# Even and odd projections of a two-layer step: rotations beside their tiles, 14 fp32 weight tiles, gate tiles moved

## What was changed

Query tiles: the rotation of tile t is issued two tiles later, inside the stream, in place of after all eight; the turning of the queries and the spread of the first are put inside tiles 8 and 9. Even projection: in each of the seven rounds, the second and sixth tile are computed from unsplit weights; ScalarE multiplies the raw weights by the norm's gain into `wgain` (sixteen 128-column operations), VectorE only counts, and TensorE makes 16 fp32 products with `x` itself. Odd layer: six tiles (q, k, v of head 0) run ahead of the loop; beside head h run q and k of head h+1, the gates of head h, then v of head h+1; head 7's two gate tiles run beside its own first two stages, and the gate's activation moves from stage 0 to stage 6.

```diff
+WHOLE = (1, 5)
...
+SLOT = ((1, Z_Q), (1, Z_Q + 1), (1, Z_K), (1, Z_K + 1), (0, Z_G), (0, Z_G + 1), (1, Z_V), (1, Z_V + 1))
...
+            wgain = sb("wgain", [P, SLOTS, UNIT], F32, part)
...
+                if p is O_IN:
+                    for i in range(ZQKV // 2):
+                        load_pair(p, i)
+                    with sp.Fori(0, HEADS - 1) as h:
+                        for n, (ahead, z) in enumerate(SLOT[::2]):
+                            load_pair(p, h * (ZH // 2) + (ZQKV // 2 + n), h * ZH + (ZH * ahead + z))
+                    load_pair(p, ZO // 2 - 1, ZO - 2)
+                    continue
...
+                        if whole:
+                            ins = mm(bank, wgain[:, 4 * j + k, c], x[:, kt, :], start=first, stop=last)
+                            continue
...
+                    if k in between:
+                        between[k]()
...
-            def rope(first, turn0):
-                for half in range(2):
-                    for t in range(4):
-                        n = turn0 + 4 * half + t
-                        if half:
-                            pe.wait_ge(RV.sem, RV.at("sin", n - 4))
-                        mm(m[t][0:32, 0:TOK], perm[:, :], ze[0:32, first + 4 * half + t, :], start=True, stop=True).then_inc(RP, 1)
+            def swap_halves(t):
+
+                pe.wait_ge(tile_free, t + 1)
+                if t >= 4:
+                    pe.wait_ge(RV.sem, RV.at("sin", t - 4))
+                mm(m[t % 4][0:32, 0:TOK], perm[:, :], ze[0:32, t, :], start=True, stop=True).then_inc(RP, 1)
...
-            stream(E_IN, 1, 4)
-
-            pe.wait_ge(tile_free, HEADS)
-            rope(Z_QB, 0)
-            pe.wait_ge(RV.sem, RV.before(HEADS))
-            for h in range(HEADS):
-                ins = tr(m[4 + h // 4][0:8, (h % 4) * P:(h % 4 + 1) * P], ze[:, Z_QB + h, SEQ:TOK], ident[:, :])
-            ins.then_inc(q8_turned, 1)
+            def turn_queries():
+                pe.wait_ge(RV.sem, RV.before(HEADS))
+                for h in range(HEADS):
+                    ins = tr(m[4 + h // 4][0:8, (h % 4) * P:(h % 4 + 1) * P], ze[:, Z_QB + h, SEQ:TOK], ident[:, :])
+                ins.then_inc(q8_turned, 1)
 
             def spread_query():
 
                 for k in range(2):
                     ins = mm(m[4 + k][:, :], ones[0:8, :], qm8[:, k * 512:(k + 1) * 512], start=True, stop=True)
                 ins.then_inc(q_spread, 1)
-            pe.wait_ge(q_picked, 1)
-            spread_query()
-            for j in range(2):
-                stream_tile(E_IN, 4, j)
+            def first_query():
+                pe.wait_ge(q_picked, 1)
+                spread_query()
+            stream_tile(E_IN, 1, 0, between={1: lambda: swap_halves(0)})
+            for t in range(3, HEADS):
+                stream_tile(E_IN, t // 2, t % 2, between={0: lambda t=t: swap_halves(t - 2)})
+            stream_tile(E_IN, 4, 0, between={0: lambda: (swap_halves(HEADS - 2), swap_halves(HEADS - 1)), 2: turn_queries})
+            stream_tile(E_IN, 4, 1, between={0: first_query})
             with pe.Fori(0, 7) as b:
                 for c in range(3):
                     for j in range(2):
-                        stream_tile(E_IN, b * 3 + (5 + c), j)
+                        stream_tile(E_IN, b * 3 + (5 + c), j, whole=2 * c + j in WHOLE)
...
-                project(HEADS - 1, s)
+                project(HEADS - 2, s)
                 retention_stage(HEADS - 2, 0, s)
             for s in range(ZH):
+                if s < 2:
+                    project(HEADS - 1, s)
                 retention_stage(HEADS - 1, 1, s)
...
+            def gain_tile(p, i, j):
+
+                for k in range(4):
+                    if k % 2 == 0:
+                        act.wait_ge(raw_landed[2 * j + k // 2], 16 * i + 16 * (p.u0 // 8 + 1))
+                    act.wait_ge(unit_used, 8 * i + (p.u0 + 4 * j + k + 1 - SLOTS))
+                    for q in range(4):
+                        c = slice(q * P, (q + 1) * P)
+                        ins = A(wgain[:, 4 * j + k, c], raw[:, 4 * j + k, c], ACT.Copy, scale=col(V_MIX0 + 4 * k + q))
+                    ins.then_inc(hi_done, 1)
...
-                    A(gate[:, :, :], zo[:, z + Z_G:z + Z_G + 2, :], ACT.Silu).then_inc(QA.sem, QA.one("silu"))
+                    act.wait_ge(tile_free, ZH * h + (O_IN.t0 + ZQKV))
...
+                    act.wait_ge(tile_free, ZH * h + (O_IN.t0 + ZQKV + 6) if more else O_OUT.t0)
+                    A(gate[:, :, :], zo[:, z + Z_G:z + Z_G + 2, :], ACT.Silu).then_inc(QA.sem, QA.one("silu"))
...
+            def pass_tile(p, i, j):
+
+                dve.wait_ge(hi_done, 8 * i + (p.u0 + 4 * j + 4))
+                dve.wait_ge(lo_done, 8 * i + (p.u0 + 4 * j))
+                dve.sem_inc(lo_done, 4)
...
-            with dve.Fori(0, 4) as i:
-                for j in range(2):
-                    lo_tile(E_IN, i + 1, j)
-                    evac(E_IN, i, j)
             dve.wait_ge(const_landed, 16 * N_CONST)
-            dve.wait_ge(tile_free, HEADS)
-            rope(Z_QB, 0)
+            for t in range(HEADS):
+                lo_tile(E_IN, t // 2 + 1, t % 2)
+                evac(E_IN, t // 2, t % 2)
+                if t >= 2:
+                    rope(t - 2)
+            for t in range(HEADS - 2, HEADS):
+                rope(t)
             share = (3, 3, 3, 3, 2, 2)
             for b in range(DEC - 1):
                 g = 0
                 dve.wait_ge(q_copied, b + 1)
                 for n, k in enumerate(share):
-                    lo_tile(E_IN, b * 3 + (5 + n // 2), n % 2)
+                    if n in WHOLE:
+                        pass_tile(E_IN, b * 3 + (5 + n // 2), n % 2)
+                    else:
+                        lo_tile(E_IN, b * 3 + (5 + n // 2), n % 2)
                     evac(E_IN, b * 3 + (4 + n // 2), n % 2)
...
+            def keep_tile(h, s, n, z):
+                dve.wait_ge(unit_used, 4 * ZH * h + (O_IN.u0 + 4 * n + 4))
+                v.tensor_tensor(zo[:, z, :], st[s % 2][:, 0:TOK], rstd[:, :], ALU.mult).then_inc(tile_free, 1)
+
             def project(h, par, s):
 
-                if isinstance(h, int) and h == HEADS - 1 and s >= ZH - 2:
+                last = isinstance(h, int) and h == HEADS - 1
+                if last:
                     lo_tile(O_OUT, 0, s % 2)
                 else:
-                    lo_tile(O_IN, h * (ZH // 2) + (s // 2 + 1), s % 2)
-                dve.wait_ge(unit_used, 4 * ZH * h + (O_IN.u0 + 4 * s + 4))
-                v.tensor_tensor(zo[:, ZH * par + s, :], st[s % 2][:, 0:TOK], rstd[:, :], ALU.mult).then_inc(tile_free, 1)
+                    lo_tile(O_IN, h * (ZH // 2) + (ZQKV // 2 + s // 2 + 1), s % 2)
+                ahead, z = (0, Z_G + s) if last else SLOT[s]
+                keep_tile(h, s, ZQKV + s, ZH * ((par + ahead) % 2) + z)
```

More of the change, by code:

```diff
@@ L78 @@
 ZO = ZH * HEADS
+ZQKV = Z_G
+SLOT = ((1, Z_Q), (1, Z_Q + 1), (1, Z_K), (1, Z_K + 1), (0, Z_G), (0, Z_G + 1), (1, Z_V), (1, Z_V + 1))
 class Steps:
@@ L144, in hybrid_step @@
             wlo = sb("wlo", [P, SLOTS, UNIT], F32R, part)
+        with ExitStack() as part:
+            wgain = sb("wgain", [P, SLOTS, UNIT], F32, part)
         with ExitStack() as part:
@@ L370, in hybrid_step @@
                       "mean", "oc", "var", "n1", "n2", "rstd", "og", "gated", "o_lo"])
-        QA = Steps(sem("ret_scalar"), ["silu", "v_rows", "kv0", "kv1", "kv2", "kv3", "o_p", "sfin", "ro0", "ro1", "ro2", "ro3", "o_s", "square", "lnv", "rough", "o_hi"])
+        QA = Steps(sem("ret_scalar"), ["v_rows", "kv0", "kv1", "kv2", "kv3", "o_p", "sfin", "ro0", "ro1", "ro2", "ro3", "o_s", "square", "silu", "lnv", "rough", "o_hi"])
         QP = Steps(sem("ret_tensor"), ["v_turned", "att", "k_turned", "t8", "o", "sfin", "kv0_0", "kv0_1", "kv0_2", "kv0_3",
@@ L426, in raw_released, with load_pair @@
                     sp.wait_ge(hs_stored, 16 * HEADS)
-            def load_pair(p, i):
+            def load_pair(p, i, at=None):
                 for half in range(4):
                     n = p.ktu * P
-                    row = i * 2 + (p.first + half // 2)
+                    row = (i * 2 + p.first if at is None else at) + half // 2
                     if not (isinstance(i, int) and p is phases[0] and i == 0):
@@ L461, in _, with stream_tile @@
                 steps.start(pe)
-            def stream_tile(p, i, j, last_k=None):
+            def stream_tile(p, i, j, last_k=None, whole=False, between={}):
                 bank = st[j][:, 0:TOK]
@@ L631, in retention_stage @@
                     pe.wait_ge(QV.sem, QV.before(h))
-                    pe.wait_ge(tile_free, ZH * h + (O_IN.t0 + ZH))
+                    pe.wait_ge(tile_free, ZH * h + (O_IN.t0 + ZQKV))
                     for s in range(2):
@@ L746, in _ @@
             stream(E_IN, 26, 28)
-            pe.wait_ge(tile_free, ZE)
             pe.wait_ge(q_copied, DEC)
-            rope(Z_KB, HEADS)
+            for h in range(HEADS):
```

(54 more changed lines are left out.)

## What the kernel has to compute

```python
def even_mix(h, pos, w_in, w_out, gn, lb, s0, attn):
    z = h @ w_in                                   # 2048 -> 7168: 56 tiles of 128 columns
    qa, fa, ia, ga, qb, kb, vb = jnp.split(z, ...)
    ...                                            # gated scan over 8 heads of qa, fa, ia
    qb = rope(qb.reshape(B, T, H_B, DH_B), pos, ROT_DIM, ROPE_THETA)   # 32 of 128 channels turn
    kb = rope(kb.reshape(B, T, H_B, DH_B), pos, ROT_DIM, ROPE_THETA)
    ob = attn(qb, kb, vb).reshape(B, T, B_W)       # decode: scores of each query over 16 pages of 128 past keys

def odd_mix(h, pos, w_in, w_out, gn, s0):
    z = h @ w_in                                   # 2048 -> 8192: 8 heads x (q, k, v, g) x 2 tiles
    q, k, v, g = jnp.split(z, ...)
    q, k = rope(q, ...), rope(k, ...)
    o, S = retention_scan(q, k, v, s0)
    o = head_layer_norm(o, gn)
    return (o * silu(g)) @ w_out, S

# h = rms_norm(x, gain): the kernel multiplies x by the gain ahead of the product and by the root after it
```

## The kernel as it stood

| | before |
|---|---|
| time, median of 3 runs | 3026.6 us (3023.88 to 3031.66) |
| profiled execution, its own time | 3031.39 us |
| its span | 3029.8 us |
| TensorE busy | 2821.7 us (93%) |
| VectorE busy | 2104.1 us (69%) |
| ScalarE busy | 1452.0 us (48%) |
| DMA | 627.90 MB, mean 207 GB/s |
| chain that ended last | PE 73%, DVE 20% |

### One profiled run, no edit

The page is one execution under the profiler, slowest core; times in us unless marked ns, Lnnn a source line. Parts: engine busy times, 40 slices in busy tenths (PEclk is TensorE's granted clock), DMA queues, the critical chain, the costliest instruction groups (busy, mean ns, idle before and its releaser), DMA issues.

```text
span 3029.8 us, 69084 instructions
## 1 busy us (share of the span) xinstructions
PE 2821.7 (93%) x22723; PEld 2665.9 (88%) x22723; DVE 2104.1 (69%) x5846; ACT 1452.0 (48%) x2767; POOL 144.6 (5%) x277
## 2 busy tenths in 40 slices
PE   7888984888999999999999999998799999999997
PEld 7788872555999999999999988897799999999997
DVE  4799997777667777567566766566566677657656
ACT  5333322333567655445455545454457755445444
POOL 0111111221000000000000000000000000000000
PEclk9899995888999999999999999999899999999999
DMA  6599984988555555555556555565355555555554
GB/s 217 200 332 333 336 290 147 334 310 307 185 177 180 185 181 182 180 181 181 187 164 222 201 190 207 206 224 184 134 171 177 186 185 181 181 180 180 186 168 137
DMA packets 181582, 627.90 MB, mean 207 GB/s; under 512 B 19536, under 2 KB 40416, under 8 KB 177104
## 3 DMA queue, kind: packets, MB, share of 16 engines
q1 hardware_dynamic: 135056, 449.74, 44.2%
q0 software_dynamic: 37920, 138.97, 13.0%
q10 hardware_dynamic: 8480, 37.59, 3.4%
HBM read 597.50 MB, written 28.73 MB: 207 GB/s over the span
## 4 chain that ended last, share of the span: by engine, by line
PE 73%; DVE 20%; issue 3%; ACT 2%; DMA 2%; DVEq 0%; ACTq 0%; POOLq 0%; POOL 0%; SPq 0%
PE stream L478 22%; PE stream L479 22%; PE stream L480 22%; DVE kring L1280 7%; DVE wlo L1157 5%; PE stream L552 1%; DMA vring<-in_cache_v 1%; PE mix L601 1%; PE mix L699 1%; DVE ze L1198 1%; PE mix L706 1%; PE mix L666 0%; DVE rows L1396 0%; DVE r L1494 0%; ACT whi L831 0%
## 5 line engine op out<-in xcount | busy, mean ns | idle before, releaser
L831 ACT ACTIVATE whi<-raw 128x512 fp32r<-128x512 f32 (+1 forms) x1696 | 1015.8, 620 | 1000.3 <-PE stream L480 805.2
L1157 DVE TENSOR_TENSOR wlo<-raw,whi 128x512 fp32r<-128x512 f32 (+1 forms) x1696 | 1098.1, 679 | 529.1 <-ACT whi L831 515.4
L478 PE MATMUL stream<-hA_hi,whi 128*128 128x264 f32 x2688 | 785.9, 292 | 72.4 <-DVE ze L1198 38.9
L478 PE MATMUL stream<-hB_hi,whi 128*128 128x264 f32 x2816 | 800.2, 284 | 2.5 <-DVE ab L1218 2.5
L479 PE MATMUL stream<-hB_lo,whi 128*128 128x264 f32 x2816 | 798.4, 284 | 0.0
L480 PE MATMUL stream<-hB_hi,wlo 128*128 128x264 f32 x2816 | 798.0, 283 | 0.0
L479 PE MATMUL stream<-hA_lo,whi 128*128 128x264 f32 x2688 | 772.7, 287 | 0.0
L480 PE MATMUL stream<-hA_hi,wlo 128*128 128x264 f32 x2688 | 771.9, 287 | 0.0
L478 PEld LDWEIGHTS stream<-hA_hi,whi 128*128 128x128 f32 x2688 | 517.4, 193 | 99.9 <-DVE wlo L1157 54.8
L478 PEld LDWEIGHTS stream<-hB_hi,whi 128*128 128x128 f32 x2816 | 531.0, 189 | 3.0 <-DVE wlo L1157 2.9
L479 PEld LDWEIGHTS stream<-hB_lo,whi 128*128 128x128 f32 x2816 | 531.4, 189 | 0.1
(11 more groups left out here) (302 smaller groups left out, 2544.0 us busy)
## 6 DMA issues: line engine op xcount, KB each, us to landing
raw<-in_w_f_in SPq DMA_DIRECT2D x352, 512.0 KB, 3.2
kring<-in_cache_k POOLq DMA_DIRECT2D x128, 512.0 KB, 5.3
raw<-in_w_f_o SPq DMA_DIRECT2D x128, 512.0 KB, 3.2
raw<-in_w_odd_in SPq DMA_DIRECT2D x128, 512.0 KB, 3.9
raw<-in_w_even_in SPq DMA_DIRECT2D x112, 512.0 KB, 6.1
vring<-in_cache_v POOLq DMA_DIRECT2D x92, 512.0 KB, 6.2
raw<-in_w_f_o SPq DMA_DIRECT2D x64, 384.0 KB, 3.5
v_spare<-in_cache_v POOLq DMA_DIRECT2D x36, 512.0 KB, 6.5
```

Source lines behind the costliest of these rows:

```text
L478: mm(bank, hi, p.src[0][:, kt, :], start=first, stop=False)
L831: A(whi[:, 4 * j + k, 0:n], raw[:, 4 * j + k, 0:n], ACT.Copy).then_inc(hi_done, 1)
L1157: v.tensor_tensor(wlo[:, 4 * j + k, 0:n], raw[:, 4 * j + k, 0:n], whi[:, 4 * j + k, 0:n].bitcast(F32), ALU.subtract).then_inc(lo_done, 1)
```

## Timing with the edit

Faster: a run takes 0.72% less time than it did.

The changed kernel takes 3007.72 us (median, 3000.7 to 3011.04), before 3026.6 us: a ratio of 0.9928, 95% interval 0.9914 to 0.9943, some 19 to 22 us (the interval reaches from 17 to 26). Timed again in the experiments it is 3005.98 against 3027.02 us, 0.9931 (0.9917 to 0.9944). The profiled execution after is 2999.1 us long and one of the shorter ones; that of before, 3029.8 us, one of the longer.

What follows compares the result with a forecast made beforehand. VectorE was taken to set the pace in the scoring rounds, with DMA engines at 0.93 limiting the relief; savings of 10 + 13 + 6.5, about 30 us off 3026.6, gave 2996 us, range 2974 to 3013.

Steps and rivals of the forecast that it cites:

- Queries: Between query tile 7's eviction and the first score: rotating beside tiles 0 to 7 hides 11.3 us; 10 us saved.
- Rounds: Scoring rounds, 110 to 420 us: 14 whole tiles drop 56 VectorE subtractions, 35 us; DMA allows about 21; 13 counted.
- the 1.75 times at which the forecast saw the kernel end slower: Scoring rounds: fp32 tiles at 1.75 times a split tile's time make TensorE cost 40 us more, about 3050; slower 0.05.
- Odd layer: Two gate tiles move into the last head's idle stretch: 11.5 us off before the loop, some 5 us delay, 6.5 saved.

Runs made afterwards that it cites:

- second profile: The changed kernel unaltered, timed and profiled again on the chip on which variants run: 3005.98 us, ratio 0.9931 to the kernel before.

## Afterwards

### Why the prediction was right, and which term was off

The main cause of the gain is VectorE's relief in the even layer: the 14 whole tiles make scoring 15.5 to 16 us shorter (343.9 to 328.4 and 327.9 us; 343.8 without them), and the rotations beside their tiles start it 9.5 to 11.5 us earlier (read from the profiles; no run took the rotations back alone). The third part, the odd layer, gave nothing or cost a little. The forecast was 2996 us in a range of 2974 to 3013, so 30 us saved; measured were 3007.7 and 3006.0, so 19 to 21. The two terms of the even layer came out as forecast or somewhat better, the third was 7 to 10 us too high, and the range was wide enough for that.

- *Queries: rotations hidden, three microseconds of small products added, the rest in series, 10 us saved.* The size holds: 11.5 us in one profile, 9.5 in the other. Its working holds in part, and some of the agreement is luck. The terms named, 11.3 hidden less 3 added, make 8.3 and not 10. Tile 7 comes 3.2 us later, as forecast for the small products (5.2 in the second profile); the rotations gave 8.0, since three still stand behind tile 7; and the steps after them, which the forecast left as they were, became 6.7 us shorter. TensorE works on two tiles meanwhile and kept a granted clock of 1.00, where it had been 0.50 to 0.57 between idle times.
- *Rounds: VectorE sets the pace and would give 35 us, but the DMA engines at a share of 0.93 leave 21 at most; 13 us saved.* It holds, 15.5 to 16 us. VectorE's waits for keys appeared as argued (13.5 and 14.3 us, where there had been none), at a share of 0.94 and 345 GB/s. That the keys' landing sets them was shown by loading half of each key page: the waits fell to 0.8 us, scoring to 313.5 us, the kernel to 2987.7 us. Whether it is the engines' rate or the depth of the key ring stays open; no run had a deeper ring. The sixteen scalings per tile on ScalarE did not count: VectorE waited for none in the rounds. Neither did TensorE, for which VectorE waited 1.9 us in all: an fp32 tile took some 7.1 us against the 5.8 between evictions of split tiles, 1.2 times as long and not the 1.75 times at which the forecast saw the kernel end slower.
- *Odd layer: 11.5 us off the tiles ahead of the loop, some 5 us given back in the last head, 6.5 us saved.* This is the term that was mis-sized: the odd layer got 0.8 us longer (3.9 in the second profile). The tiles ahead of the loop did shrink by two evictions of 5.8 us, and the last head gave back 1.5 us in place of 5. What the sum lacked was the gate's activation, moved from a head's stage 0 to its stage 6. Its table load (1.28 us) and itself (0.65 us) stand between the variance and its logarithm on ScalarE; VectorE's wait for the root went from 2.23 to 4.06 us. VectorE ends the head's last stage that much later, and TensorE waits for that end ahead of the next head's first stage (1.1 us at five heads, where it had not waited). Between the sixth and seventh eviction that is 1.83 us in each of seven heads, 12.8 us. With the activation moved behind the rounding of the head's last tile, and nothing else changed, the interval fell back to 6.69 us.
- *What hid it.* The odd loop stops TensorE at each of its two jumps back; the evictions across a jump come later by 7.4 and 8.0 us before the change, by 6.7 and 7.0 after it (7.8 each in the second profile). The forecast did not know of it; as the stop was there on both sides, it changed the outcome by 2 us at most. But it governs what undoing a part shows: without the whole tiles the kernel took 3004.1 us, no more than with them, because the stops vanished with the shift of the code by 64 instructions. With the tiles kept and the code shifted alike by added waits, they vanished too, and the kernel took 2991.4 us. Taking the stops out of the lengths of the odd layer (each eviction across a jump, less 6.0 us), it is 505 us with the odd layer as before, 507 as changed, and 495 with the activation moved late: the new order of tiles is worth some 10 us, the activation's place costs 12.

Open in part: with the activation late, TensorE's program is the changed kernel's and lies where it lay, yet the stops are 11.8 and 11.6 us, 4 us longer each. At the first jump the first block of instructions lands 4.1 us after TensorE's last product there began; in the changed kernel it was 0.3 us. The DMA engines were at a share of 0.93 while TensorE stood (1744.9 to 1750.6 us); that they delayed the block is not shown.

### What to carry to other kernels

Price what moves with a rearrangement, not the moved work alone: an operation of 0.65 us that needs another table, put into the chain that ends with a head's result, cost 12 us over seven heads, more than the two tiles gained. Compare lengths of stretches, not only times: an undone part can shift another loop's code by 64 instructions and give back all that it loses. Look at the DMA engines' share before relieving a busy engine: here, at 0.93, the relief gave 15.5 us, and 30 with half of the keys' bytes gone.

### What the runs showed of the hardware

The odd layer's loop, 2029 TensorE instructions in the compiled programs, runs three times and so jumps back twice. Evictions across the jump came 11.7 to 17.8 us apart, 5.7 to 11.8 us later than elsewhere, when it began at instruction 7793 (before), 8116 (odd layer as before) or 7922 (as changed). They came 6.0 to 7.8 us apart when it began at 7986, once by more products in an earlier loop, once by waits put ahead of it. The DMA records of all eight profiles say what TensorE waits for. At each of the 16 jumps a block of 16 KB of instructions lands on queue 8, and TensorE goes on 1.3 to 1.8 us behind it. At 7986 this gap between products is 1.7 to 2.3 us, at 7793 and 8116 it is 4.4 to 5.7 us. At 7922 there are two, 1.7 to 6.0 us and, after a single product, 3.6 to 5.8 us more for a second block. Gaps of up to 2.3 us the profile puts down to the next weights, so in those TensorE may not have waited for the block alone.

The Trainium skill, "Runtime: NRT & Kernel Launch", section "Instruction fetch mechanics", says that instructions are refilled in blocks of 16 KiB, which are 256 instructions, and that a taken branch whose target isn't in the "current 2-page window" waits for a fetch. The trace agrees: a block is fetched at every jump, also where no stop shows. The same section gives TensorE room for 2048 instructions; that the 2029 of the loop were all kept for the next pass does not show at any of the four starts, for ten blocks are fetched between the first jump and the second with the loop at 7922 and at 7986 alike. Why the blocks come so much later at some starts, no run here settles.

The table loads took 1.28 us each, as the Trainium skill has it ("ScalarE: Activation LUTs", section "What ACT_TABLE_LOAD costs", 1283 ns). The same section of the Trainium skill adds a drain of about 1380 ns to every switch; here the whole of a load and a 0.65 us activation lengthened the interval by 1.83 us, so no such drain shows.
